# Old sample rows folded in two halves, earlier weight requests, two squares moved, and five output steps ahead of the last convolution

## The edit

Five things change in the list of steps and in what the steps do. The convolution fold of the samples' old rows becomes two steps of two channel groups each, and the first, with the pooling fold, moves ahead of tile 2's output steps, the second behind the second gated group of tile 4; the loads of the old rows go ahead of that of tile 4's input. GpSimd asks for the folded keys' weights after the second pooling group of tile 4, not after the fourth. Squares and tree of tile 2's first norm, and of attention's third block, are made earlier, those of tile 4's first norm later on VectorE by a step. Five of tile 3's output steps stand ahead of tile 4's convolution, and the sum of its layer norm comes an output step later. A last piece of each sample's output product costs 2.0 and not 1.2.

```diff
@@ first_steps
             yield "ev", t, c
             yield "tanh", t, c
+            if (t, c) == (0, 3):
+                yield "sq", "n1", 2, 0
             yield "glu", t, c
...
     yield "cw", 3
-    yield "sq", "n1", 2, 0
     yield "sq", "n1", 2, 1
     for t in range(2):
         for c in range(4):
             yield "a", t, c
-            if (t, c) == (0, 3):
+            if (t, c) == (0, 0):
                 yield "tree", "n1", 2
-            if (t, c) == (1, 1):
+            if (t, c) == (1, 0):
                 yield "sum", "n1", 2
                 yield "rs", "n1", 2
@@ third_steps
     yield "pool", 3
-    yield "sq", "n1", 4, 0
-    yield "sq", "n1", 4, 1
+    yield "samph",
+    yield "samp", 0
     for j in range(8):
         yield "wo", 2, j
-        if j == 2:
+        if j == 1:
+            yield "sq", "n1", 4, 0
+            yield "sq", "n1", 4, 1
+        if j == 3:
             yield "tree", "n1", 4
-        if j == 4:
+        if j == 5:
             yield "sum", "n1", 4
             yield "rs", "n1", 4
@@ last_steps
-    yield "samph",
     yield "a", 4, 0
...
             yield "pme", 3
+        if c == 1:
+            yield "samp", 1
     yield "sq", "n2", 1, 0
     yield "sq", "n2", 1, 1
-    yield "samp",
     yield "tree", "n2", 1
-    for j in range(4):
+    for j in range(5):
         yield "wo", 3, j
     yield from conv_steps(4)
     yield "sum", "n2", 1
-    for j in range(4, 8):
+    for j in range(5, 8):
         yield "wo", 3, j
-        if j == 5:
+        if j == 6:
             yield "lnsum", 4
             yield "ln", 4
             yield "rs", "n2", 1
...
+        if j == 2:
+            yield "sq", "n2", 2, 0
+            yield "sq", "n2", 2, 1
+        if j == 7:
+            yield "tree", "n2", 2
@@ attn_steps
         if u == 17:
             yield "pv", 2, 6
-            yield "pv", 2, 7
         if u >= 2:
             yield "tr", u - 2
+        if u == 17:
+            yield "pv", 2, 7
...
-            yield "sq", "n2", 2, 0
-            yield "sq", "n2", 2, 1
         if u == 3:
-            yield "tree", "n2", 2
-        if u == 4:
             yield "sum", "n2", 2
             yield "rs", "n2", 2
             yield "sq", "n2", 3, 0
-        if u == 5:
+        if u == 4:
             yield "sq", "n2", 3, 1
@@ sample_tokens
-    return out + [(("s_w", i), 1.2) for i in range(8)] + [(("s_xs",), 0.0)]
+    return out + [(("s_w", i), 2.0) for i in range(8)] + [(("s_xs",), 0.0)]
@@ vector
                 elif what == "samph":
                     e.wait_ge(*d_sp.at(0))
+                    e.wait_ge(*d_sc.at(0))
...
                 elif what == "samp":
-                    e.wait_ge(*d_sc.at(0))
-                    for c in range(4):
+                    cs = (2 * st[1], 2 * st[1] + 1)
+                    for c in cs:
                         e.tensor_tensor(out=scv[:, c], ...)
...
@@ gpsimd
-                        if t == 4 and i == 3:
+                        if t == 4 and i == 1:
                             e.wait_ge(*dv.at(("samp",)))
                             e.wait_ge(*mm.at(("kv", 1, 3)))
                             for r in range(8, 12):
                                 load_ring(r)
@@ sync
                     if w == 1 and i == 3:
+                        load(d_sp, 0, spv.rearrange("p c b k -> p (c b k)"), sp_d)
+                        load(d_sc, 0, scv.rearrange("p c b k -> p (c b k)"), sc_d)
                         for q in range(4):
                             e.wait_ge(*s_kv[q].at(1))
-                        e.wait_ge(*mm.at(("kv", 1, 3)))
                         load(d_x[4][0], 0, X[4], xtile(x_d, 4))
-                        load(d_sp, 0, spv.rearrange("p c b k -> p (c b k)"), sp_d)
-                        load(d_sc, 0, scv.rearrange("p c b k -> p (c b k)"), sc_d)
```

## What the kernel has to compute

```python
def pool_mixer(a_ext, start_pos, w_map, b_map, scale):      # a_ext holds 15 older rows ahead of the new ones
    ...
        win_sum = cg[:, POOL_HIST + 1:] - cg[:, POOL_HIST + 1 - w: POOL_HIST + 1 - w + L]
        outs.append(win_sum / cnt - af[:, POOL_HIST:, sl])

def conv_mixer(g_ext, w_dw, b_dw, ln_g, ln_b):               # g_ext holds 30 older rows
    y = lax.conv_general_dilated(g_ext, w_dw[:, None, :], window_strides=(1,), padding='VALID', ...)
    yf = (y + b_dw).astype(jnp.float32)
    mu = jnp.mean(yf, axis=-1, keepdims=True)
    var = jnp.mean(jnp.square(yf - mu), axis=-1, keepdims=True)
    yn = (yf - mu) * lax.rsqrt(var + EPS) * ln_g + ln_b
    return jax.nn.silu(yn)

def layer(x, ...):
    u = rmsnorm(x, g_mix) @ w_in
    a, val, gate = u[..., :512], u[..., 512:1024], u[..., 1024:]
    glu = val * jax.nn.sigmoid(gate)
    ya = pool_mixer(concat(pool_hist, a)); yb = conv_mixer(concat(conv_hist, glu))
    x = x + jnp.concatenate([ya, yb], axis=-1) @ w_out
    x = x + cross_attn(rmsnorm(x, g_attn), mk, mv, w_q, w_o)
    h = rmsnorm(x, g_ffn)
    x = x + (jax.nn.silu(h @ w_gate) * (h @ w_up)) @ w_down
    return x, a_ext[:, -POOL_HIST:], g_ext[:, -CONV_HIST:]
```

## Baseline

| | us |
|---|---|
| time, median of 3 runs (867.88 to 985.22) | 873.78 |
| the profiled execution's own time | 864.23 |
| its span, on the slowest core (851.5 to 862.6) | 862.6 |
| TensorE matmul busy | 810.8 (94%) |
| VectorE busy | 505.2 (59%) |
| ScalarE busy | 319.1 (37%) |
| GpSimd busy | 213.7 (25%) |
| share of TensorE in the chain that ended last | 82% |
| share of DMA in it | 8% |
| mean granted TensorE clock, by core | 0.985 to 0.993 |

### Profiler output for the unedited kernel

How to read it: one execution, slowest core, us unless ns; L and a number is a source line. 1 busy time by engine, 2 the same in 40 slices (tenths; PEclk the granted TensorE clock), 3 DMA queues, 4 the chain that set the end, 5 groups by cost and what they waited for, 6 DMA issues and landing times.

```text
span 862.6 us, 15703 instructions; the slowest of 8 cores (851.5 to 862.6 us)
## 1 busy us (share of the span) xinstructions
PE 810.8 (94%) x5180; PEld 449.7 (52%) x5197; DVE 505.2 (59%) x1008; ACT 319.1 (37%) x548; POOL 213.7 (25%) x304
## 2 busy tenths in 40 slices
PE   2989999998698999999999999999999999999995
PEld 1445656555454444445555555555555555555552
DVE  2586657587567996732124898577966841243212
ACT  2346464774628645311122231334114312223111
POOL 2148764658187000321000111001110110000000
PEclk9999999999899999999999999999999999999998
DMA  8948784604836802899984588533874643000101
GB/s 200 189 120 227 137 186 124 230 2 94 131 66 95 150 1 57 160 199 210 169 146 74 86 147 175 96 49 51 169 160 62 96 92 128 1 1 40 41 1 77
DMA packets 34799, 95.72 MB, mean 111 GB/s; under 512 B 4352, under 2 KB 10240, under 8 KB 32768
## 3 DMA queue, kind: packets, MB, share of 16 engines
q0 software_dynamic: 22608, 52.05, 39.5%
q1 hardware_dynamic: 11248, 39.03, 13.7%
q10 hardware_dynamic: 864, 3.64, 1.2%
HBM read 121.84 MB, written 17.23 MB: 161 GB/s over the span
## 4 chain that ended last, share of the span: by engine, by line
PE 82%; DMA 8%; DVE 5%; issue 2%; ACT 1%; SPq 1%; DVEq 0%; POOL 0%; ACTq 0%; POOLq 0%
PE ps L719 53%; PE ps L875 18%; PE ps L762 9%; DMA arena<-x 4%; DVE arena L1157 3%; DMA arena<-w_qt 2%; PE ps L773 1%; DMA arena<-arena 1%; DMA arena<-w_o 1%; SPq L1671 1%; PE ps L847 1%; DVE arena L1181 0%; ACT arena L987 0%; DVE arena L1183 0%; PE ps L818 0%
## 5 line engine op out<-in xcount | busy, mean ns | idle before, releaser
L719 PE MATMUL ps<-arena 128*128 128x416 bf16 (+3 forms) x2785 | 507.8, 341 | 10.3 <-DVE arena L1183 4.0
L719 PEld LDWEIGHTS ps<-arena 128*128 128x128 bf16 x2802 | 268.2, 98 | 238.9 <-issue 13.7
L875 PE MATMUL ps<-arena 128*128 128x416 bf16 (+1 forms) x880 | 156.5, 338 | 0.0
L1133 ACT ACTIVATE arena<-ps 128x416 f32<-128x416 f32 (+1 forms) x110 | 56.6, 514 | 235.3 <-PE ps L719 169.0
L1412 DVE TENSOR_TENSOR arena<-ps,arena 128x416 bf16<-128x416 f32 (+1 forms) x110 | 64.6, 587 | 132.9 <-PE ps L719 109.5
L875 PEld LDWEIGHTS ps<-arena 128*128 128x128 bf16 x880 | 85.7, 98 | 66.8
L1157 DVE SCALAR_TENSOR_TENSOR arena<-arena 128x416 bf16<-128x416 f32 (+9 forms) x160 | 97.2, 659 | 20.4 <-ACT arena L949 20.4
L762 PE MATMUL ps<-arena 128*128 128x416 bf16 (+1 forms) x480 | 90.9, 346 | 18.7 <-DVE arena L1190 17.4
L1472 DVE SCALAR_TENSOR_TENSOR arena<-arena 128x256 f32<-128x256 bf16 x252 | 104.5, 478 | 3.2 <-DMA arena<-ck 2.9
L762 PEld LDWEIGHTS ps<-arena 128*128 128x128 bf16 x480 | 47.4, 100 | 60.0 <-issue 26.3
L1552 POOL TENSOR_TENSOR arena<-arena 128x430 f32<-128x430 f32 (+7 forms) x50 | 50.6, 1012 | 55.8 <-DVE arena L1275 28.7
(11 more groups left out here) (118 smaller groups left out, 527.8 us busy)
## 6 DMA issues: line engine op xcount, KB each, us to landing
arena<-w_gu POOLq DMA_DIRECT2D x44, 256.0 KB, 15.5
arena<-arena SPq DMA_DIRECT2D x40, 223.0 KB, 5.7
arena<-ck POOLq DMA_DIRECT2D x32, 256.0 KB, 4.7
arena<-cv POOLq DMA_DIRECT2D x32, 256.0 KB, 4.5
y<-arena SPq DMA_DIRECT2D x8, 832.0 KB, 7.0
arena<-x SPq DMA_DIRECT2D x3, 1664.0 KB, 11.6
arena<-w_down POOLq DMA_DIRECT2D x2, 2048.0 KB, 52.7
arena<-x SPq DMA_DIRECT2D x4, 832.0 KB, 9.8
```

The source lines that it names most:

```text
L719: ins = e.matmul(out=out, lhsT=l, rhs=r, start=(n == 0), stop=(n == len(pairs) - 1))
L875: ins = e.matmul(out=b[:, 0:n], lhsT=dn[j][:, 128 * d:128 * d + 128], rhs=inter[:, j, 0:n], start=(j == 0), stop=(j == NJ - 1))
L1133: e.activation(out=sgv[:, 0:n], in_=psf(key)[:, 0:n], func=AF.Silu).then_inc(*ac.up(("free",) + key, ("sg", f, j)))
```

## A guess before measuring

TensorE was taken to bound the kernel, leaving only idle time and lower-clock time to regain. Terms of 4 + 2 + 1 + 1.5 - 1 = 7.5 us gave 866 us from 873.78 us, range 857 to 875 us.

## On the chip

The edit hardly moved the run time (+0.45%).

The changed kernel took 872.89 us, the kernel before 868.88 us (medians of 22 runs each on one chip). The ratio is 1.0045, with a 95% interval of 1.0028 to 1.0062: slower by a little under half a per cent, 4.0 us, where a gain of 7.5 us was forecast. That forecast started from 873.78 us, the median of the first three runs of the kernel before; over 22 runs this median is 868.88 us.

The account below looks back on a forecast made before the run.

Parts of the forecast that it names:

- The request was forecast to keep 4 us: End of the mixer: w_qt asked for at about 200 us removes 5.8 us of waits; 4 us kept, partly clock.
- the convolution's wait for its copies: Tile 4's convolution: its wait of 2.39 us grows by some 3 us, of which the fifth output step fills 1.4 us.
- The last copies were to be requested 2 us later: Tile 4's last shift: half of the fold ahead of two gated groups on VectorE makes it about 2 us later.
- The waits of 3.06 and 2.72 us for w_qt: Folded keys' products: with w_qt there before 220 us, these waits, 5.8 us together, go.
- The clock was said to fall less: End of the mixer: part of the 4 us kept is a TensorE clock that falls less.
- The strongest way to the other side: w_qt's 2 MB crowd the shift's copies; convolution and what follows start 8 us later, clock falls longer; about 877 us.
- Tile 2's first norm: The wait of 2.56 us for tile 2's fold should mostly go; counted as 2 us.
- Attention's start: The wait of 2.11 us behind ScalarE's exponentials should mostly go; counted as 1 us.
- The samples' output: The wait of 2.06 us for w_o should mostly go; counted as 1.5 us.
- The later tree of tile 4's norm: Tile 4's norm: its later tree costs about 1 us.
- These four terms: The smaller terms: 2 us for tile 2's fold, 1 for attention's start, 1.5 for w_o, less 1 for the later tree.

## Afterwards

### Why the prediction was wrong

The change was forecast to save 7.5 us, and the kernel became 4.0 us slower. The main cause of the measured outcome is the early request for the folded keys' weights (w_qt). It puts 2 MB into the DMA engines just ahead of the last shift copies, which then land 14.2 us after their request instead of 5.6 us on the slowest cores, and the second half of the last tile's convolution waits 8.0 us instead of 2.4 us, in a stretch where no other work is left for TensorE. With that request alone put back the kernel took 862.32 us beside 865.09 us of the kernel before, ratio 0.9962; with only the fold, the loads and the early request taken from the change it took 870.11 us, ratio 1.0065, on the same chip.

- **The request was forecast to keep 4 us; it cost about 6 us.** The step that failed is the size of one term: the convolution's wait for its copies was to grow by some 3 us, of which a fifth output step would fill 1.4 us. With that fifth step in place it grew from 2.4 to 9.5 us in sum on the slowest cores (7.98 us ahead of the second half and 1.56 us ahead of the first), and on the eight cores it was 8.9 to 11.6 us. From the end of tile 3's convolution to the end of the keys' products took 63.0 us and not 57.0 us. I had read the copies' 5.64 us and the weights' 16.92 us in the rows, and written that they would share the engines, but I priced the sharing without adding the two up. The 2.1 MB at the 230 GB/s of that stretch are 9.1 us, which with the copies' own 5.6 us makes 14.7 us, by estimate; the copies took 14.2 to 16.2 us on the eight cores. For half of the bytes the same estimate gives 10.2 us, and 8.6 to 10.7 us were measured.
- **The last copies were to be requested 2 us later, because half of the samples' fold now stands ahead of them on VectorE.** They were not: their issuing ended 24.7 us behind the end of tile 3's convolution, and 24.6 us before.
- **The waits of 3.06 and 2.72 us for w_qt did go,** as forecast. But part of that gain was never there to be had. With the request put back, the keys' products on the slowest core waited 5.31 us for ScalarE's SiLU behind the layer norm, and 0.47 and 1.64 us for weights. Even in the kernel before three of eight cores waited 3.2 to 4.8 us for that step first. And in the changed kernel, with all weights there, the keys' products still wait 1.02 and 2.17 us for ScalarE.
- **The clock was said to fall less; on the median core it fell further.** Between the end of tile 3's convolution and the end of the keys' products the mean granted clock was 0.89 and not 0.96, and TensorE's busy time 49.1 us and not 47.4 us. This is the smaller part of the loss: its idle time there grew by 4.7 us. The two slowest cores don't show it. Behind the idle 8 us the granted clock was 0.75 and then 0.56, and half a convolution took 4.23 us where 2.78 us is its time at the full clock, but it had taken 4.46 us in the kernel before, and over the whole stretch the mean clock of the slowest core was 0.94 in the changed kernel and 0.90 in the kernel before.
- **The strongest way to the other side was named rightly:** the 2 MB crowd the copies, all behind them starts some 8 us later, and the clock falls longer. The second half of the convolution began 38.3 us behind the end of tile 3's, against 29.7 us before: 8.6 us later. It was made a side case with 877 us, 3.2 us above the median that the forecast started from, though it was the likeliest one; 4.0 us were measured.
- **Tile 2's first norm was to give 2 us; it gave none.** With that part alone the kernel took 865.59 us beside 865.09 us, ratio 1.0008 (0.9984 to 1.0032). The fold ended some 1.1 us earlier and the sum was moved up by some 1.4 us, so the wait went from 2.56 to 2.86 us.
- **Attention's start was to give 1 us.** From the end of the keys' products to the end of the first down projection the median core took 236.3 us and not 239.4 us, 3.1 us less; the wait behind the exponentials, 1.9 to 2.1 us on every core before, is gone on every core. How much each of the moves there gave was not tried apart.
- **The samples' output was to give 1.5 us, and the later part of the kernel gave 1.1 us** (376.5 to 375.4 us on the cores that were not slowed by their clock). The wait of 2.06 us for w_o that the term was read from stood on the slowest core; two others had one, of 1.0 and 1.7 us, and five had none.
- **The later tree of tile 4's norm was to cost 1 us.** No such cost shows: the sum behind it waits 0.23 to 0.56 us in the changed kernel where it waits at all, and 0.26 to 0.28 us before.
- **These four terms were put at 3.5 us in sum.** The changed kernel with the request put back was 0.38% faster than the kernel before, which is 3.3 us (1.4 to 5.2 us by its interval). That the sum fits is in part luck: the first norm gave nothing, attention three times its term, the later tree cost nothing, and the fifth output step, which stayed in that kernel, belonged to the other term.

What stays open: on the first chip the changed kernel's profile shows a granted clock of 0.84 to 0.85 on cores 0 to 3 between 75 and 85 us, and of 0.94 to 0.96 between 240 and 300 us, where the kernel before shows 1.00 on them, and its slowest core was one of these. The changed kernel on another chip had 0.91 to 0.92 in the first stretch and 0.99 to 1.00 in the second, and its ratio there was 1.0017 (0.9993 to 1.0041), not 1.0045. On a further chip the first stretch had 1.00 on all cores both with the first norm's move alone and in the changed kernel with only the request put back, so that move does not always bring the dip. With half of the request early, two of the cores had 0.92 there, and the kernel took 862.22 us beside 864.20 us. Whether it belongs to the kernel, to the chip or to both was not settled. It may be worth 1 to 4 us of the first ratio, by estimate: two later tiles of the feed-forward took cores 0 and 1 191.2 us there, and cores 4 to 7 187.3 us. Open too is the start of the kernel: tile 3's convolution ended at 178.0 us on the median core and not at 175.6 us, a difference within the spread of the cores.

The Trainium skill states in "DMA: Bandwidth & Descriptors", section "Issuing engines are not separate DMA queues", that transfers issued by different engines run on the same 16 DMA engines and interleave. This trace agrees: with GpSimd's w_qt requests in flight SyncE's last four copies of 223 KB took 9.7 to 14.7 us, where the eight of the kernel before took a median of 4.3 us.

### What to carry to other kernels

Before a request is moved earlier, look for what will be in the DMA engines with it, and add the transfers' times up. A small copy that TensorE waits for is worth more than a large load that it will want later. If the load has to start early, split it and send only as much as fits ahead of the copy; here half of it early took 862.22 us, and all of it early 867.20 us, on one chip. When a wait is to go, read which wait stands behind it. And when a fold is moved up to shorten its consumer's wait, moving the consumer up too can undo it; to leave the consumer where it was is the obvious next try, and was not measured here.

### What was not expected of the hardware

The copies got less than an equal share. On the slowest core, 0.9 MB of shifts (four copies of 223 KB) and the conv_t and pool_t stores behind them met 2 MB of weights. The copies took 9.7, 12.6, 14.7 and 14.2 us to land, in the order of their issue, and the four pieces of weights 7.5, 10.4, 12.8 and 15.5 us. The last copy landed at 221.1 us and the last piece of weights at about 220.9 us. With an equal share of the 230 GB/s the copies and as many bytes of weights, 1.8 MB, would have been through at the latest some 8 us after the last of the four was issued, by estimate; it took 14.2 us. So the copies did not slip in between the larger load's pieces and finish first; both ended together. The small stores of 92 and 62 KB behind them took 14.6 and 14.0 us, against 5.4 and 4.2 us before. Why the sharing comes out like this, the runs do not show.
